# Half of a gate tile's products taken into the last tile of a recurrence, in four blocks

## The chip, the cores and the metric

The kernel runs on one core of a Trainium2 chip. The metric is the time of one execution in device microseconds; the kernel before took 1121.36 us, the median of three runs (1119.14 to 1122.92).

## The reference

One inference step of an encoder layer, for a prompt of 512 tokens and 8 samples of 16 new tokens (640 token columns in all, D = 1024):

```
h = RMSNorm(x);  proj = h @ w_in        # q, k, v, indexer, RWKV columns, gates ga and gb
z_a = attention(q, k, v, top-k mask from the indexer, T5 bias) @ w_att_out
rw  = RWKV-7 over time: S = S*decay - (S kk) b^T + v k^T ;  y = S r ;  GroupNorm(y), bonus, gate
z_b = rw @ w_rw_out
x   = x + (sigmoid(ga) * z_a + sigmoid(gb) * z_b) @ w_out
x   = x + relu(RMSNorm(x) @ w_ff1)^2 @ w_ff2 ;  y = RMSNorm(x)
```

All of it is in float32. A dense product is made from three passes on split factors: high x high, high x low, low x high.

## The kernel before

Everything is staged by hand: each engine has one list of instructions, and semaphores order the engines against each other. Channels lie on the 128 partitions and the 640 tokens along the columns. Weights stream in units of 4 x 128 columns (512 rows of a matrix by 128 outputs): SyncE loads a unit into `w_raw`, GpSimd splits it into `w_hi` and `w_lo` (`split`, L680, L681, L683, two slots each), TensorE multiplies it (`gemm`, L794 for 384 token columns and L795 for 256, in four blocks of 128 rows, each of three passes). Two units make one tile of 128 outputs.

The stages that matter here come one after the other:

- RWKV in `NT` = 5 tiles of 128 tokens. Each tile has two chunks of 64 tokens. For chunk c TensorE takes products of the state (`pe_from_state`), multiplies with a triangular inverse (`pe_u`), and gathers the state's sum (`pe_to_state`, `pe_u_to_state`); VectorE then adds and scales the state (`dve_state`), and the second chunk's `pe_from_state` waits for that. ScalarE copies `g` and `u` between the steps (`act_g`, `act_u`). At the end of a tile `pe_outputs` makes y; VectorE centres it (`dve_y_centre`), ScalarE squares it, VectorE makes the variance and, behind ScalarE's root, the reciprocal root (`dve_y_root`, L2291), and GpSimd multiplies y with it (`norm_y`, L712).
- In tiles 0 to 3 the work of the following tile stands between these steps on TensorE. In the last tile (i = 4) there is none. There TensorE also turns the values of the attention (`vT`) into token rows, for the samples (`v_new`) and the prompt (`v_prompt`), and turns y of tile 3 (`pe_y_turn`).
- Attention in `STEPS` = 16 steps d, woven with the 16 units of the two merge gates' first tiles: logits of step d, the first unit of gate tile d (`U_GATE + 2*d`), transposed probabilities of step d - 1, the second unit, weighted values of step d - 1. On VectorE the top-k rounds (L2109, L2115) are spread over the steps.

Two orders written into the code matter. GpSimd splits the units `U_GATE` and `U_GATE + 1` before RWKV begins, but `U_GATE + 2` and all behind it only after `norm_y` of the last tile:

```
            norm_y(NT - 1)
            ...
            for d in range(STEPS):
                split_units(U_GATE + 2 * d + 2, U_GATE + 2 * d + 4)
```

And VectorE, in step 0, takes both reductions of the logits (`reduced`, L2378) before the variance of the last y (`dve_y_var`), and two top-k rounds before the root:

```
                if d == 0:
                    dve_y_var(NT - 1)
                ...
                topk_rounds(done_rounds, early)
                if d == 0:
                    dve_y_root(NT - 1)
```

PSUM: `acc` has two halves of two banks each, `acc[:, 0, :]` and `acc[:, 1, :]`; gate tiles are summed in `tile_acc[1]`, which lies in the second half, logits in the first. `wk` has four banks.

Of the kernel before, what the change touches and what calls it, by code (L numbers as in the profile page):

```python
# [23 lines left out]
ACT = mybir.ActivationFunctionType  # L24


D, SEQ, NB, DSEQ, PAST = 1024, 512, 8, 16, 512
TS = NB * DSEQ
T = SEQ + TS
P = 128  # L30
# [5 lines left out]
NT = T // P  # L36
# [9 lines left out]
COLUMNS = (slice(0, 3 * P), slice(3 * P, T))  # L46
UNIT = 4 * P
WIN_TILES = 25
U_GATE = 2 * WIN_TILES
# [58 lines left out]
RAW, SPLIT = 4, 2  # L108
# [206 lines left out]
def build(nc, dram):  # L315
# [8 lines left out]
    w_hi = at("w_hi", 8, [P, SPLIT, UNIT], F32R)  # L324
    w_lo = at("w_lo", 12, [P, SPLIT, UNIT], F32R)
    h_hi = at("h_hi", 16, [P, KD, T], F32R)
    h_lo = at("h_lo", 36, [P, KD, T], F32R)
# [21 lines left out]
    vT = at("vT", 129, [P, T])  # L349
# [5 lines left out]
    ident, mean_d, head_sum, head_mean = (const1[:, n * P:(n + 1) * P] for n in range(4))  # L355
# [61 lines left out]
    v_new = at("v_new", W0 + 50.8125, [DSEQ, NB, P])  # L417
# [29 lines left out]
    with ExitStack() as ctx:  # L447
# [3 lines left out]
        acc = ctx.enter_context(nc.psum_tensor("acc", [P, 2, 1024], F32))  # L451
# [3 lines left out]
        tile_acc = [acc[:, n, A0:A0 + T] for n in range(2)]  # L455
# [324 lines left out]
        def _(pe):  # L780
            mm, tr = nc.tensor.matmul, nc.tensor.transpose

            def gemm(u, out, first, last, x_hi, x_lo, k0, slot=None, each=None, his=w_hi, los=w_lo):

                pe.wait_ge(w_split, u + 1)
                s = u % SPLIT if slot is None else slot
                for b in range(4):
                    if each is not None:
                        sems, base_ = each
                        pe.wait_ge(sems[b % len(sems)], base_ + b // len(sems) + 1)  # L790
                    w_h, w_l = his[:, s, b * P:(b + 1) * P], los[:, s, b * P:(b + 1) * P]
                    for n, (w_, x_) in enumerate(((w_h, x_hi), (w_h, x_lo), (w_l, x_hi))):
                        go, end = first and b == 0 and n == 0, last and b == 3 and n == 2
                        mm(out[:, 0:CUT], w_, x_[:, k0 + b, 0:CUT], start=go, stop=end)  # L794
                        done = mm(out[:, CUT:T], w_, x_[:, k0 + b, CUT:T], start=go, stop=end)  # L795
                done.then_inc(w_used, 1)
# [250 lines left out]
            def pe_from_state(i, c, a):  # L1047

                t = TILE_AT[i]
                pe.wait_ge(fv_mm, i + 1)  # L1050
                pe.wait_ge(state_set, 2 * t + c + 1)
                for j in range(4):
                    for p in range(2):
                        done = lone(wk[half(c), p, (4 * a + j) * HD:(4 * a + j + 1) * HD], ar[half(p), j, t, a, half(c)],
                                    state[half(p), j, :], False)
                if a == 0:
                    done.then_inc(g_mm, 1)
# [20 lines left out]
            def pe_to_state(i, c):  # L1078

                t = TILE_AT[i]  # L1080
                for j in range(4):
                    for p in range(2):
                        at_ = t * P + HD * p
                        lone(wk[half(p), 3, j * HD:(j + 1) * HD], kt[half(c), j, at_:at_ + HD], vt[half(c), j, at_:at_ + HD], j == 0)

            def pe_u_to_state(i, c):

                t = TILE_AT[i]
                pe.wait_ge(u_set, g_sets(i) + c + 1)
                for j in range(4):  # L1090
                    for p in range(2):
                        at_ = t * P + HD * p
                        done = lone(wk[half(p), 3, j * HD:(j + 1) * HD], bt[half(c), j, at_:at_ + HD], u_sb[half(c), 4 * p + j, :],
                                    False)
                done.then_inc(state_mm, 1)

            def pe_outputs(i):

                pe.wait_ge(u_set, g_sets(i + 1))
                if i:  # L1100
                    pe.wait_ge(state_mm, 2 * i)
                for j in range(4):
                    for c, p in QUADRANTS:
                        done = lone(wk[half(c), p, (4 + j) * HD:(5 + j) * HD], br[i % 2][half(c), 4 * p + j, 1, :],
                                    u_sb[half(c), 4 * p + j, :], False)
                done.then_inc(y_mm, 1)

            def pe_y_turn(i, out):

                pe.wait_ge(y_normed, i + 1)  # L1110
                for j in range(4):
                    done = tr(out[:, j * P:(j + 1) * P], ar[:, j, TILE_AT[i], 1, :], ident)
                done.then_inc(yt_mm, 1)
# [129 lines left out]
            pe.wait_ge(inv_set, 2 * stage(i, merges(i)))  # L1243
            pe_from_state(i, 0, 0)
            for b in range(NB):
                tr(acc[0:DSEQ, 1, b * P:(b + 1) * P], vT[:, SEQ + b * DSEQ:SEQ + (b + 1) * DSEQ], ident)
            for n in range(4):
                done = tr(acc[:, 0, n * P:(n + 1) * P], vT[:, n * P:(n + 1) * P], ident)
            done.then_inc(v_mm, 1)
            pe.wait_ge(turn_set, 3 * i + 3)  # L1250
            pe.wait_ge(yt_set, i - 1)
# [1 line left out]
            pe_from_state(i, 0, 1)  # L1253
            pe_to_state(i, 0)
            pe_u_to_state(i, 0)
            pe_from_state(i, 1, 0)
            pe.wait_ge(v_set, 1)
            pe_y_turn(i - 1, acc[:, 1, 0:512])
            pe_u(i, 1)
            pe_from_state(i, 1, 1)  # L1260
            pe_to_state(i, 1)
            pe_u_to_state(i, 1)
            pe_outputs(i)


            def gate_stat(j):
# [6 lines left out]
            def logits(d):  # L1273

                q, j = divmod(d, 4)
                w = MASK_W[q]
                if d:
                    pe.wait_ge(logit_set, unit(d, 0))
                else:
                    pe.wait_ge(rep_set, 2)  # L1280
                    pe.wait_ge(v_set, 2)
                if q and j == 0:
                    pe.wait_ge(mask_set, (0, 1, 2, 4)[q])
                out = [acc[:, 0, g * 512:g * 512 + w] for g in range(2)]
                for g in range(2):
                    mm(out[g], qT[half(g), j, q * P:(q + 1) * P], kT[half(g), 0:w], start=True, stop=False)  # L1286
                for g in range(2):
                    mm(out[g], ident_b[:], amask[:, MASK_AT[q]:MASK_AT[q] + w], start=False, stop=True).then_inc(logit_mm, 1)
# [62 lines left out]
            for d in range(STEPS):  # L1351
                logits(d)
                if d in NORM_AT:
                    pe.wait_ge(turned_set, turn_unit(d - 1, 0))
                    gate_stat(NORM_AT[d])
                if d:
                    pe.wait_ge(gate_read, d + SEED)
                else:
                    pe.wait_ge(yt_set, NT - 1)
                gemm(U_GATE + 2 * d, tile_acc[1], True, False, h_hi, h_lo, 0)  # L1360
                if d == 1:
                    pe_y_turn(NT - 1, wk[:, 3, :])
                if d >= S_FIRST:
                    sample_logits(d)
                if d:
                    if d in NORM_AT:
                        pe.wait_ge(gn_read, NORM_AT[d] + 1)
                    turn(d - 1)
                if d > S_FIRST:
                    sample_weigh(d - 1)  # L1370
                gemm(U_GATE + 2 * d + 1, tile_acc[1], False, True, h_hi, h_lo, 4)
                if d >= S_FIRST:
                    sample_turn(d)
                if d:
                    weigh(d - 1)
# [97 lines left out]
        def _(act):  # L1473
# [222 lines left out]
            def act_g(i, rows):  # L1696
                act.wait_ge(g_mm, g_sets(i) + rows.start // HD + 1)
                do(A(g_sb[rows].rearrange("q (p j) d -> q p (j d)", p=2), wk[rows, 0:2, 0:256], ACT.Copy), g_set)

            def act_u(i, c):  # L1700
                act.wait_ge(u_mm, g_sets(i) + c + 1)
                for p in range(2):
                    src = wk[half_a(c ^ p), 2, 4 * c * HD:4 * (c + 1) * HD]
                    do(A(columns(u_sb[half_a(c), 4 * p:4 * p + 4]), src, ACT.Copy), u_set if p else None)
# [15 lines left out]
            def act_y_turned(i, src):  # L1720
                act.wait_ge(yt_mm, i + 1)
                do(A(ar[:, :, TILE_AT[i], 0, :], src.rearrange("p (j c) -> p j c", j=4), ACT.Copy), yt_set)
# [52 lines left out]
            act_u(i, 0)  # L1775
            act.wait_ge(v_mm, 1)
            act.wait_ge(s_stored, 16 * NB // 2)
            do(A(v_new[:].rearrange("p b c -> p (b c)"), acc[0:DSEQ, 1, :], ACT.Copy), v_set)
            do(A(v_prompt[:].rearrange("p b c -> p (b c)"), acc[:, 0, 0:512], ACT.Copy), v_set)
            act_g(i, upper)  # L1780
            act_y_turned(i - 1, acc[:, 1, 0:512])
            act_u(i, 1)
            act.wait_ge(y_mm, NT)

            def tiles_a(x):
# [890 lines left out]
```

## Time and profile before

| | |
|---|---|
| median of three runs | 1121.36 us |
| the profiled execution, its own time | 1120.84 us |
| its span in the trace | 1119.1 us |
| TensorE busy | 1082.4 us, 97% of the span |
| VectorE, GpSimd, ScalarE busy | 708.9, 633.5, 396.4 us |
| mean granted TensorE clock | 0.987 of full |

Times in the trace count from the span's start, and 1.74 us of the execution's time lie outside the span. The granted clock has two levels, 1.00 (2.4 GHz) and 0.50 (1.2 GHz). A name such as `wk<-u_sb,bt` reads: into `wk`, from `u_sb` and `bt`. A matmul in 32-bit floats leaves two records, so eight in the code are sixteen in the trace.

### The profile page before, as it was taken

What the parts mean: (1) busy time and instruction counts of PE and PEld (TensorE: products, weight loads), DVE (VectorE), ACT (ScalarE), POOL (GpSimd) and SP (SyncE); (2) the same over time, 40 slices, a digit from 0 to 9 for tenths busy, and PEclk for the clock granted to TensorE, in tenths of its full rate; (3) what the DMA queues carried; (4) which work ended last, traced back from release to release, by engine and by line L of the source; (5) the groups of instructions that cost most, each with busy time, mean ns of one, the idle gap of its engine ahead of it and who ended that gap; (6) DMA issues with size and microseconds to landing.
All of it is one profiled execution on the core that took longest, in us unless ns stands there. A gap on an engine that the chain in (4) does not pass through costs nothing.

```text
span 1119.1 us, 23855 instructions
## 1 busy us (share of the span) xinstructions
PE 1082.4 (97%) x9685; PEld 1019.4 (91%) x9693; DVE 708.9 (63%) x1219; ACT 396.4 (35%) x756; POOL 633.5 (57%) x687
## 2 busy tenths in 40 slices
PE   8999999998898999999999999999999999999995
PEld 7977999987888898888899999999999999999995
DVE  7973779965666587672254335675467547745786
ACT  6343344533333433333331123332234224413453
POOL 7832476641322256433256665688568767866783
PEclk9999999999989899999999999999999999999998
DMA  7443532300100321222142223231322132213122
GB/s 254 106 85 64 96 115 66 121 21 2 41 3 8 124 95 57 76 76 76 48 151 76 76 76 105 74 93 50 105 79 72 58 106 92 78 37 113 47 76 95
DMA packets 48338, 89.30 MB, mean 80 GB/s; under 512 B 6728, under 2 KB 11216, under 8 KB 48048
## 3 DMA queue, kind: packets, MB, share of 16 engines
q1 hardware_dynamic: 43568, 77.88, 22.1%
q10 hardware_dynamic: 4672, 10.04, 4.5%
q8 instruction: 71, 1.16, 0.4%
q14 instruction: 27, 0.22, 0.1%
HBM read 80.06 MB, written 7.83 MB: 79 GB/s over the span
## 4 chain that ended last, share of the span: by engine, by line
PE 72%; DVE 19%; issue 4%; ACT 2%; POOL 2%; DMA 1%; SPq 0%; DVEq 0%; POOLq 0%; ACTq 0%
PE acc L794 19%; PE acc L795 12%; PE wk L1431 8%; PE acc L1431 7%; PE wk L794 6%; PE wk L795 4%; PE wk L954 2%; DVE hid_lo L2465 2%; PE acc L1004 1%; PE acc L1029 1%; PE wk L1313 1%; DVE invs L2253 1%; DVE xT L2052 1%; PE acc L1286 1%; DVE w_sum L2516 1%
## 5 line engine op out<-in xcount | busy, mean ns | idle before, releaser
L683 POOL TENSOR_TENSOR w_lo<-w_raw,w_hi 128x512 fp32r<-128x512 f32 x178 | 245.9, 1381 | 14.8
L680 POOL TENSOR_TENSOR w_hi<-w_raw,ones_w 128x32 fp32r<-128x32 f32 x178 | 60.2, 338 | 306.6 <-PE acc L795 248.9
L794 PE MATMUL acc<-h_hi,w_hi 128*128 128x384 f32 x424 | 150.7, 356 | 1.6 <-POOL w_lo L683 1.4
L794 PE MATMUL acc<-h_lo,w_hi 128*128 128x384 f32 x424 | 143.4, 338 | 0.0
L794 PE MATMUL acc<-h_hi,w_lo 128*128 128x384 f32 x424 | 143.3, 338 | 0.0
L681 POOL TENSOR_SCALAR w_hi<-w_raw 128x480 fp32r<-128x480 f32 x178 | 120.8, 679 | 0.1
L795 PE MATMUL acc<-h_hi,w_hi 128*128 128x256 f32 x424 | 118.4, 279 | 0.0
L795 PE MATMUL acc<-h_lo,w_hi 128*128 128x256 f32 x424 | 118.4, 279 | 0.0
L795 PE MATMUL acc<-h_hi,w_lo 128*128 128x256 f32 x424 | 118.4, 279 | 0.0
L794 PEld LDWEIGHTS acc<-h_hi,w_hi 128*128 128x128 f32 x424 | 79.8, 188 | 9.3 <-issue 5.1
L758 POOL TENSOR_TENSOR p_lo<-w_sum,p_hi 128x512 fp32r<-128x512 f32 x44 | 65.2, 1487 | 28.0 <-ACT p_hi L1961 28.0
L795 PEld LDWEIGHTS acc<-h_hi,w_hi 128*128 128x128 f32 x424 | 79.9, 188 | 0.4
L795 PEld LDWEIGHTS acc<-h_lo,w_hi 128*128 128x128 f32 x424 | 79.7, 188 | 0.0
L794 PEld LDWEIGHTS acc<-h_lo,w_hi 128*128 128x128 f32 x424 | 79.6, 188 | 0.0
L795 PEld LDWEIGHTS acc<-h_hi,w_lo 128*128 128x128 f32 x424 | 79.6, 188 | 0.0
L794 PEld LDWEIGHTS acc<-h_hi,w_lo 128*128 128x128 f32 x424 | 79.6, 188 | 0.0
L1930 ACT ACTIVATE squares<-scaled 128x640 f32<-128x640 f32 x32 | 23.7, 741 | 128.8 <-DVE scaled L2472 128.8
L730 POOL TENSOR_TENSOR merge<-br,e_masks 128x512 f32<-128x512 f32 x19 | 23.9, 1270 | 56.2 <-PE acc L1004 36.9
L2522 DVE TENSOR_TENSOR x<-x,wk 128x320 f32<-128x320 f32 x64 | 30.2, 485 | 28.2 <-PE wk L1431 27.6
L2522 DVE TENSOR_TENSOR x<-x,acc 128x320 f32<-128x320 f32 x64 | 30.1, 483 | 25.4 <-PE acc L1431 25.0
L1431 PE MATMUL wk<-hid_hi,p_hi 128*128 128x320 f32 x144 | 44.7, 310 | 1.4 <-DVE scaled L2472 1.3
L1431 PE MATMUL acc<-hid_hi,p_hi 128*128 128x320 f32 x144 | 44.7, 310 | 0.2
(459 smaller groups left out, 3134.3 us busy)
## 6 DMA issues: line engine op xcount, KB each, us to landing
w_raw<-w SPq DMA_DIRECT2D x178, 256.0 KB, 2.6
w_block<-w SPq DMA_DIRECT2D x64, 256.0 KB, 2.9
line_scratch<-line ACTq DMA_DIRECT2D x8, 384.0 KB
xT<-xT SPq DMA_DIRECT2D x4, 640.0 KB, 6.8
x<-xT ACTq DMA_DIRECT2D x1, 2560.0 KB, 9.1
bias_p<-line_scratch SPq DMA_DIRECT2D x8, 256.0 KB, 4.4
kc<-k_cache SPq DMA_DIRECT2D x8, 256.0 KB, 2.5
vc<-v_cache SPq DMA_DIRECT2D x8, 256.0 KB, 2.6
```

The lines of the kernel that those rows point to most:

```text
L680: nc.gpsimd.tensor_tensor(hi[:, s, 0:LEAD], w_raw[:, r, 0:LEAD], ones_w[:], ALU.mult).then_inc(w_high, 1)
L681: nc.gpsimd.tensor_scalar(hi[:, s, LEAD:], w_raw[:, r, LEAD:], 1.0, 1.0, ALU.mult, ALU.mult).then_inc(w_high, 1)
L683: nc.gpsimd.tensor_tensor(lo[:, s, :], w_raw[:, r, :], hi[:, s, :].bitcast(F32), ALU.subtract).then_inc(w_split, 1)
L730: nc.gpsimd.tensor_tensor(merge[n % 2][:], br[i % 2][:, :, 0, :], over_heads(m, NH), ALU.mult).then_inc(merge_set, 1)
L758: nc.gpsimd.tensor_tensor(lo, factor(FACTORS[k % PRODUCTS][0]), hi.bitcast(F32), ALU.subtract).then_inc(p_split, 1)
L794: mm(out[:, 0:CUT], w_, x_[:, k0 + b, 0:CUT], start=go, stop=end)
L795: done = mm(out[:, CUT:T], w_, x_[:, k0 + b, CUT:T], start=go, stop=end)
L954: return mm(out, lhsT, rhs, start=start, stop=True, skip_group_check=True)
L1431: done = mm(out, w_[:, b * P:(b + 1) * P], x_[:, b, x, :], start=first and b == 0 and m == 0, stop=b == PAIRS - 1 and m == 2, skip_group_c ...
L1930: A(squares[:, r, :], scaled[:, r, :], ACT.Square).then_inc(hid_sq, 1)
L2465: V.tensor_tensor(hid_lo[:, j, lo:hi, :].rearrange("p n t -> p (n t)"), src, hid_hi[:, j, lo:hi, :].rearrange("p n t -> p (n t)").bitcast( ...
L2522: V.tensor_tensor(x, x, product_banks(quarter, g)[FACTORS[n][2]], op).then_inc(out_read, 1)
```

## The change

The first unit of the first gate tile (`U_GATE`) is no longer multiplied in step 0 of the attention. Its four blocks are a new function, and its calls stand inside the last RWKV tile: one after the first chunk's `pe_u_to_state`, one before the second chunk's `pe_u_to_state`, two behind `pe_outputs`. The prompt's values are turned after the second chunk's `pe_from_state`, no longer before the first `pe_u`; the second chunk's `pe_to_state` comes before them; y of tile 3 is turned after the last `pe_from_state`. Because the gate tile now holds the second half of `acc`, values and y are turned into the first half.

```diff
+            def first_gate_block(b):
+
+                pe.wait_ge(w_split, U_GATE + 1)
+                s = U_GATE % SPLIT
+                w_h, w_l = w_hi[:, s, b * P:(b + 1) * P], w_lo[:, s, b * P:(b + 1) * P]
+                for n, (w_, x_) in enumerate(((w_h, h_hi), (w_h, h_lo), (w_l, h_hi))):
+                    for cols in COLUMNS:
+                        done = mm(tile_acc[1][:, cols], w_, x_[:, b, cols], start=b == 0 and n == 0, stop=False)
+                if b == 3:
+                    done.then_inc(w_used, 1)
...
             for b in range(NB):
-                tr(acc[0:DSEQ, 1, b * P:(b + 1) * P], vT[:, SEQ + b * DSEQ:SEQ + (b + 1) * DSEQ], ident)
-            for n in range(4):
-                done = tr(acc[:, 0, n * P:(n + 1) * P], vT[:, n * P:(n + 1) * P], ident)
+                done = tr(acc[0:DSEQ, 0, b * P:(b + 1) * P], vT[:, SEQ + b * DSEQ:SEQ + (b + 1) * DSEQ], ident)
             done.then_inc(v_mm, 1)
...
             pe_u_to_state(i, 0)
+            first_gate_block(0)
             pe_from_state(i, 1, 0)
+            pe_to_state(i, 1)
             pe.wait_ge(v_set, 1)
-            pe_y_turn(i - 1, acc[:, 1, 0:512])
+            for n in range(4):
+                done = tr(acc[:, 0, n * P:(n + 1) * P], vT[:, n * P:(n + 1) * P], ident)
+            done.then_inc(v_mm, 1)
             pe_u(i, 1)
             pe_from_state(i, 1, 1)
-            pe_to_state(i, 1)
+            pe_y_turn(i - 1, acc[:, 0, 512:1024])
+            first_gate_block(1)
             pe_u_to_state(i, 1)
             pe_outputs(i)
+            for b in range(2, 4):
+                first_gate_block(b)
...
                     pe.wait_ge(v_set, 2)
+                    pe.wait_ge(yt_set, NT - 1)
...
                 if d:
                     pe.wait_ge(gate_read, d + SEED)
-                else:
-                    pe.wait_ge(yt_set, NT - 1)
-                gemm(U_GATE + 2 * d, tile_acc[1], True, False, h_hi, h_lo, 0)
+                    gemm(U_GATE + 2 * d, tile_acc[1], True, False, h_hi, h_lo, 0)
...
-            do(A(v_new[:].rearrange("p b c -> p (b c)"), acc[0:DSEQ, 1, :], ACT.Copy), v_set)
+            do(A(v_new[:].rearrange("p b c -> p (b c)"), acc[0:DSEQ, 0, :], ACT.Copy), v_set)
+            act_g(i, upper)
+            act_u(i, 1)
+            act.wait_ge(v_mm, 2)
             do(A(v_prompt[:].rearrange("p b c -> p (b c)"), acc[:, 0, 0:512], ACT.Copy), v_set)
-            act_g(i, upper)
-            act_y_turned(i - 1, acc[:, 1, 0:512])
-            act_u(i, 1)
+            act_y_turned(i - 1, acc[:, 0, 512:1024])
```

On TensorE in the last RWKV tile, from the first chunk's `pe_u_to_state` (`wk<-u_sb,bt`) to the second chunk's `pe_u` (`wk<-g_sb,invs`), this stands before:

```order
L954 MATMUL wk<-u_sb,bt 64x64 x8
L954 MATMUL wk<-state,ar 64x64 x8
L1112 MATMUL acc<-const_75,ar 128x128 x4
L1065 MATMUL wk<-g_sb,invs_117 64x64 x8
L954 MATMUL wk<-state,ar 64x64 x8
```

and this now:

```order
L954 MATMUL wk<-u_sb,bt 64x64 x8
L1115 MATMUL acc<-h_hi,w_hi 128x384
L1115 MATMUL acc<-h_hi,w_hi 128x256
L1115 MATMUL acc<-h_lo,w_hi 128x384
L1115 MATMUL acc<-h_lo,w_hi 128x256
L1115 MATMUL acc<-h_hi,w_lo 128x384
L1115 MATMUL acc<-h_hi,w_lo 128x256
L954 MATMUL wk<-state,ar 64x64 x8
L954 MATMUL wk<-vt,kt 64x64 x8
L1270 MATMUL acc<-const_75,vT 128x128 x4
L1065 MATMUL wk<-g_sb,invs_117 64x64 x8
L954 MATMUL wk<-state,ar 64x64 x8
```

A block of six gate products came in ahead of the second chunk's first product with the state, and the turn of y (L1112) gave its place to the state's sum (`wk<-vt,kt`) and the turn of the prompt's values (L1270).

On TensorE between `pe_outputs` (`wk<-u_sb,br`) and step 0's logits (`acc<-kT,qT`, then the mask) this stands before:

```order
L954 MATMUL wk<-u_sb,br_115 64x64 x16
L1286 MATMUL acc<-kT,qT 128x128 x2
L1288 MATMUL acc<-amask,ident_b 128x128 x2
L794 MATMUL acc<-h_hi,w_hi 128x384
L795 MATMUL acc<-h_hi,w_hi 128x256
```

and now, from the last block's first product on:

```order
L1115 MATMUL acc<-h_hi,w_hi 128x384
L1115 MATMUL acc<-h_hi,w_hi 128x256
L1115 MATMUL acc<-h_lo,w_hi 128x384
L1115 MATMUL acc<-h_lo,w_hi 128x256
L1115 MATMUL acc<-h_hi,w_lo 128x384
L1115 MATMUL acc<-h_hi,w_lo 128x256
L1303 MATMUL acc<-kT,qT 128x128 x2
L1305 MATMUL acc<-amask,ident_b 128x128 x2
L794 MATMUL acc<-h_hi,w_hi 128x384
L795 MATMUL acc<-h_hi,w_hi 128x256
```

Two blocks (twelve products) stand between the outputs and the logits, and only one unit of the gate tile, not two, stands behind the logits.

## Rows read from the trace of the kernel before

**Rows 1.** The page: engines' busy time, span share, instructions.

```profile
PE 1082.4 (97%) x9685; PEld 1019.4 (91%) x9693; DVE 708.9 (63%) x1219; ACT 396.4 (35%) x756; POOL 633.5 (57%) x687
```

**Rows 2.** Waits of TensorE from 386 to 620 us: total us, times, longest.

```profile
PE wk L1336 <- DVE prob_s L2386: 1.2, 2, 0.8
```

**Rows 3.** Timeline of TensorE: start, duration, operation, idle before it with its releaser.

```profile
350.43 1.10 PE L954 MATMUL wk<-u_sb,br 64*64 64x64 f32 x32
...
364.94 0.60 PE L1248 MATMUL acc<-const,vT 128*128 128x128 f32 x4
365.46 0.62 PE L1065 MATMUL wk<-g_sb,invs 64*64 64x64 f32 x13
...
367.03 0.68 PE L954 MATMUL wk<-u_sb,bt 64*64 64x64 f32 x16
368.79 0.68 PE L954 MATMUL wk<-state,ar 64*64 64x64 f32 x16 [1.08 <-DVE state L2264]
369.40 0.65 PE L1112 MATMUL acc<-const,ar 128*128 128x128 f32 x4
370.15 0.69 PE L1065 MATMUL wk<-g_sb,invs 64*64 64x64 f32 x10
...
373.86 1.97 PE L954 MATMUL wk<-u_sb,br 64*64 64x64 f32 x32
```

**Rows 4.** The same timeline, gate products and logits.

```profile
378.72 0.34 PE L794 MATMUL acc<-h_hi,w_hi 128*128 128x384 f32 x1
...
379.60 0.34 PE L794 MATMUL acc<-h_hi,w_hi 128*128 128x384 f32 x1
...
384.09 0.49 PE L1286 MATMUL acc<-kT,qT 64*128 64x128 f32 x4
384.51 0.28 PE L1288 MATMUL acc<-amask,ident_b 128*128 128x128 bf16 x2
385.93 0.41 PE L794 MATMUL acc<-h_hi,w_hi 128*128 128x384 f32 x1 [1.13 <-POOL w_lo L683]
```

**Rows 5.** Timeline of VectorE.

```profile
375.87 0.69 DVE L2271 TENSOR_REDUCE y_mean<-wk 128x8 f32<-128x512 f32 x1 [1.24 <-PE wk L954]
...
377.41 0.28 DVE L2378 CUSTOM_DVE_ANT_0 logit<-acc,bias_p 128x128 f32<-128x128 f32 x1
...
381.11 0.54 DVE L2115 MATCH_REPLACE8 score<-max,score 128x384 f32<-128x384 f32 x1
381.97 0.17 DVE L2291 TENSOR_TENSOR y_tmp<-y_var,y_rs 128x8 f32<-128x8 f32 x1 [0.32 <-ACT y_rs L1718]
```

**Rows 6.** Timeline of ScalarE.

```profile
364.16 0.59 ACT L1698 ACTIVATE g_sb<-wk 64x512 f32<-64x512 f32 x1 [3.14 <-PE wk L954]
...
378.24 1.28 ACT L1800 ACT_TABLE_LOAD   x1
...
381.73 0.21 ACT L1718 ACTIVATE y_rs<-y_var 128x8 f32<-128x8 f32 x1
```

**Rows 7.** Timeline of GpSimd.

```profile
382.61 1.04 POOL L712 TENSOR_TENSOR ar<-ar,y_rs 128x512 f32<-128x512 f32 x1 [20.55 <-DVE y_rs L2295]
...
384.51 1.27 POOL L683 TENSOR_TENSOR w_lo<-w_raw,w_hi 128x512 fp32r<-128x512 f32 x1
```

**Rows 8.** Windows of 1 us; the third value from the end is the granted clock.

```profile
342.00:343.00 1.00, 0.21 (x7) 0.24 (x9) 0.94 (x3) 0.00 (x0) 0.00 (x0) 1.00 0.00 0
343.00:344.00 1.00, 1.00 (x29) 1.00 (x27) 0.87 (x2) 0.20 (x1) 0.00 (x0) 0.51 0.00 0
...
346.00:347.00 1.00, 1.00 (x35) 1.00 (x31) 0.00 (x0) 0.60 (x2) 0.82 (x1) 0.79 0.00 0
...
370.00:371.00 1.00, 0.90 (x22) 0.85 (x23) 0.00 (x0) 0.70 (x2) 0.00 (x0) 0.66 1.02 389
...
377.00:378.00 1.00, 1.00 (x7) 1.00 (x7) 0.91 (x5) 0.41 (x1) 0.00 (x0) 0.93 0.95 336
...
386.00:387.00 1.00, 1.00 (x7) 1.00 (x8) 0.96 (x4) 0.00 (x0) 0.92 (x2) 1.00 0.21 49
```

## The prediction

> **What bounds the kernel now.** I read the page first. TensorE is busy for 97% of the span [rows 1], so a change pays only where TensorE stands still or runs below full clock. Then the waits behind this place: from 386 to 620 us TensorE's largest wait has 1.2 us in total [rows 2]. Hence a shift of TensorE at 386 us reaches the end of the program undiminished, and the question is when the first product of the second gate tile starts, 385.93 us before [rows 4].
>
> The timeline around the last RWKV tile shows three losses. TensorE idles 1.08 us before the second chunk's product with the state, for VectorE's state [rows 3]. It idles 1.13 us before the second gate tile, for GpSimd's split [rows 4]. And between them it is slow: the granted clock falls at about 370.3 us (the slice 370 to 371 has 0.66) and is back by about 377.1 (0.93 in the next slice shown) [rows 8]; the same 32 records of `pe_outputs` take 1.97 us there and 1.10 us in the tile before [rows 3].
>
> The second idle time is the one that decides. Before 385.93 there stands a chain on three other engines. The last y's mean starts on VectorE at 375.87, the logits are reduced from 377.41, the second top-k round ends at 381.65 (381.11 + 0.54), the root's correction starts at 381.97 after ScalarE's root at 381.73 + 0.21 [rows 5, 6]. GpSimd scales y at 382.61, then splits the unit `U_GATE + 2`, whose low part ends at 385.78 [rows 7]. TensorE starts 0.15 us later. So what the change is worth is what it does to this chain, not how many products it takes out of TensorE's way.
>
> **The change, part by part.** Nothing is removed or added in work: 24 products of a gate unit, 8 transposes and 8 small products stand in another place. No transfer is touched; the loads behind the gate units feed splits that come after `U_GATE + 2`, so their start doesn't matter here.
>
> *Prompt values out of the way.* Four transposes cost 365.46 - 364.94 = 0.52 us ahead of the first `pe_u`. Its input is copied at 364.16 + 0.59 = 364.75, so it can start at 364.94 [rows 3, 6]. All behind moves up by 0.52 us: the second chunk's product with the state may start at 368.27.
>
> *Block 0.* One block is 379.60 - 378.72 = 0.88 us [rows 4]. It follows `pe_u_to_state` (16 records, 0.61 us start to start, as 369.40 - 368.79) and lies inside the wait for the state of 1.08 us [rows 3]. I cost it at nothing; without that cover it would cost 0.88 us.
>
> *The second chunk.* From 368.27: product with the state 0.61, state's sum 0.61, prompt transposes 0.52, which puts the second `pe_u` at 370.01 instead of 370.15. Its g is copied by about 369.6 (0.59 us of copy behind the product) and doesn't bind. Three such groups took 367.03 - 365.46 = 1.57 us at full clock [rows 3], so `pe_u` and the next product take two thirds, 1.05. The turn of y takes 0.60 (the row has 0.65 with its tail), block 1 takes 0.88, `pe_u_to_state` 0.61. The outputs then start at 373.15.
>
> *The clock.* The row shows a fall about 1.5 us after an idle time of 1.08 us among small products, and a fall at 343.0 right after a slice in which TensorE was busy for 0.21 us [rows 8]. With dense products in that idle time I take the clock as full through the tile. Then the outputs take 1.10 us and end at 374.25, and y's mean starts 1.58 us earlier than before, at 374.29.
>
> *Blocks 2 and 3.* They stand between outputs and logits. The logits start at 373.15 + 1.03 (the outputs without their tail of 0.07) + 1.76 = 375.94 and take 0.42 + 0.28 us [rows 4], so the reduction starts at about 376.69. VectorE keeps its order: the reductions stand ahead of the variance and wait although y's mean is done by 375.85. Here 0.86 us of the 1.58 is given back; the reduction gains only 0.72. Behind it the top-k rounds end at 380.93. The root's correction waited 0.32 us for ScalarE before [rows 5]; ScalarE's load for the exponentials (1.28 us) [rows 6] waits for the reduced logits too but no longer for the square, and its root is done at about 380.9. So the correction starts at about 380.96, 1.0 us earlier, and with it GpSimd's scaling, split, and TensorE's second gate tile: 384.93.
>
> *What is late next.* TensorE has one gate unit less behind the logits. It begins the second unit at 376.5, ends it 3.53 us later (four blocks), takes the next logits (0.7) and stands still from 380.7 to 384.9: 4.2 us instead of 1.13. The 3.5 us that the blocks save come out as waiting for GpSimd.
>
> *The clock after that wait.* No row has 4.2 us of idle time inside the kernel. The bounds are these. After 1.13 us of idle time amid dense products the clock stayed full (1.00 at 386) [rows 4, 8]; this gives 0. After the idle time before 343 it was half until 346.4 (0.79 in slice 346), 3.4 us; in the tile in question it was half for 6.8 us [rows 8]. At half clock half of the work is lost, so 1.7 or 3.4 us. An idle time four times 1.13 us is nearer to the rows with a fall. I take the shorter stretch, of which a little may lie in the idle time: 1.5 us.
>
> The Trainium skill, "TensorE: Matmul & The Clock Gate", section "HAM oscillation — how this bites in real kernels", tells of a kernel whose product bursts are parted by waits and says that the clock falls in each wait and each next burst starts at half. By that rule the wait that grows here costs clock, and the sum is 1121.3; without it 1119.8. The trace here agrees for the idle time before 343 us and not for the one before 385.93 us.
>
> *The sum.* The profiled execution took 1120.84 us (span 1119.1 and 1.74 outside), 0.52 below the median of 1121.36. 1120.84 - 1.0 + 1.5 = 1121.3 us. That is the median again.
>
> **Rivals.**
>
> *The clock doesn't fall after the wait.* For it speaks the full clock at 386 us. It gives 1120.84 - 1.0 = 1119.8 us.
>
> *It falls for the longer stretch.* 1120.84 - 1.0 + 3.4 = 1123.2 us.
>
> *The clock falls in the RWKV tile all the same.* Most of what stands there is still small products and transposes. Then 4.24 us of work (370.01 to 374.25) takes 1.97 / 1.10 = 1.8 times as long and the outputs end at 377.6; blocks 2 and 3 and the logits put the reduction at 380.1, 2.65 us later than before, and the correction 2.4 us later. With 1.5 us for the clock after the wait it is 1120.84 + 3.9 = 1124.7 us: slower. It decides if the fall comes before about 370.6 us and lasts until the outputs; against it speaks that block 0 fills the only idle time of that stretch.
>
> *GpSimd doesn't hold the second gate tile.* Were the split of `U_GATE + 2` done in time, TensorE would go on at 380.7, 5.2 us earlier: 1115.6 us. It needs the split ahead of the last scaling of y, and GpSimd's list has it behind; I keep it for a chain read wrongly.
>
> **How the numbers follow.** Half clock for about one stretch after the wait (1120.8 to 1122, with 1121.3 the middle) has 0.5, no fall 0.2, the longer fall 0.12, the fall in the tile 0.1, no hold by GpSimd 0.04; 0.04 stays for the spread of single runs (1119.14 to 1122.92 before). About 0.3%, 3.4 us, is what a measurement here can tell from no change: below 1118.0 lies only the last rival and some of the spread, 0.06; above 1124.7 most of the fall in the tile and some spread, 0.09. The range 1119.2 to 1123.4 holds the first three cases, 0.82.
>
> **What would show it.** Right: no idle time before the second chunk's product with the state beyond 0.3 us; clock 1.00 through the tile; outputs in about 1.1 us; y's mean about 1.6 us earlier but the reduction only 0.7, with VectorE idle between them for the logits; GpSimd's last scaling about 1 us earlier; TensorE waiting some 4 us for `w_lo` before the second gate tile, and a half clock soon after. Wrong: the wait at the second gate tile under 2 us (then the chain runs otherwise than I read it), the clock at half in the tile, or at full after the wait.

## The result, and the profile after

The changed kernel took 1125.03 us, the median of ten runs (1123.49 to 1125.35), beside 1121.45 us for ten of the kernel before; the ratio is 1.0025 with a 95% interval of 1.0015 to 1.0034. It is slower by 0.25%, 1.7 to 3.8 us. The forecast was 1121.3 us in a range of 1119.2 to 1123.4: too low, and its range missed the time. The profiled execution took 1125.09 us with a span of 1123.3 us. Single slow runs, far above the rest of their kernel's (1494.83 us and more), are left out of the medians and ratios below.

TensorE after, from the last RWKV tile's first product to the turn of the last y in step 1 (start, duration, operation, idle before it; each row of a gate block, `acc<-h,w` in x2, is two products, one per column group, since these leave one record each):

```profile
363.37 2.08 PE L954 MATMUL wk<-vt,kr 64*64 64x64 f32 x64
...
369.33 0.56 PE L1115 MATMUL acc<-h_hi,w_hi 128*128 128x384 f32 x2
...
370.47 0.51 PE L954 MATMUL wk<-state,ar 64*64 64x64 f32 x10
...
375.51 1.15 PE L954 MATMUL wk<-u_sb,br 64*64 64x64 f32 x32 [0.16 <-PE wk L954]
376.59 0.55 PE L1115 MATMUL acc<-h_hi,w_hi 128*128 128x384 f32 x2
...
378.54 0.49 PE L1303 MATMUL acc<-kT,qT 64*128 64x128 f32 x4
...
383.18 0.28 PE L1305 MATMUL acc<-amask,ident_b 128*128 128x128 bf16 x2
387.41 0.66 PE L794 MATMUL acc<-h_hi,w_hi 128*128 128x384 f32 x1 [3.94 <-POOL w_lo L683]
387.87 0.41 PE L795 MATMUL acc<-h_hi,w_hi 128*128 128x256 f32 x1
...
393.59 0.60 PE L1123 MATMUL wk<-const,ar 128*128 128x128 f32 x4
```

Block 0 lies where TensorE idled for 1.08 us before [rows 3]; no wait is left there. The outputs take 1.15 us, at full clock. Blocks 2 and 3 and the logits follow, then the second unit, and then TensorE stands still for 3.94 us where it stood 1.13 us [rows 4]. The unit behind it takes from 387.41 to 393.59, 6.18 us; at full clock it takes 3.6 (the table below).

VectorE after: y's mean, the reduction of the logits, the root's correction.

```profile
376.70 0.69 DVE L2287 TENSOR_REDUCE y_mean<-wk 128x8 f32<-128x512 f32 x1 [0.41 <-PE wk L954]
...
379.35 0.29 DVE L2394 CUSTOM_DVE_ANT_0 logit<-acc,bias_p 128x128 f32<-128x128 f32 x1 [1.03 <-PE acc L1305]
...
383.46 0.17 DVE L2307 TENSOR_TENSOR y_tmp<-y_var,y_rs 128x8 f32<-128x8 f32 x1 [0.28 <-ACT y_rs L1733]
```

ScalarE after: the load for the exponentials, and the root of the last y.

```profile
379.73 1.28 ACT L1816 ACT_TABLE_LOAD   x1 [0.68 <-DVE least L2394]
...
383.22 0.21 ACT L1733 ACTIVATE y_rs<-y_var 128x8 f32<-128x8 f32 x1
```

GpSimd after: the scaling of the last y, and the low part of the second gate tile's first unit.

```profile
384.10 1.04 POOL L712 TENSOR_TENSOR ar<-ar,y_rs 128x512 f32<-128x512 f32 x1 [19.92 <-DVE y_rs L2311]
...
386.00 1.27 POOL L683 TENSOR_TENSOR w_lo<-w_raw,w_hi 128x512 fp32r<-128x512 f32 x1
```

These answer to [rows 5 to 7]. VectorE now waits 1.03 us for the logits, which come behind two blocks, and everything down to the split follows from it: 4.11 us from the reduction to the correction (4.56 before), 0.64 to the scaling as before, then the split, and TensorE 0.14 us behind it.

Windows of 1 us after (the first share is TensorE's busy time, the third value from the end the granted clock):

```profile
370.00:371.00 1.00, 1.00 (x25) 0.77 (x25) 0.33 (x1) 0.00 (x0) 0.00 (x0) 1.00 1.08 315
377.00:378.00 1.00, 1.00 (x9) 1.00 (x8) 0.93 (x3) 0.00 (x0) 0.00 (x0) 1.00 0.49 152
386.00:387.00 1.00, 0.00 (x0) 0.00 (x0) 0.94 (x3) 0.00 (x0) 1.00 (x1) 0.66 0.00 0
388.00:389.00 1.00, 1.00 (x6) 1.00 (x5) 0.97 (x6) 0.27 (x1) 0.92 (x2) 0.50 0.55 141
...
393.00:394.00 1.00, 1.00 (x9) 1.00 (x8) 0.97 (x2) 0.00 (x0) 0.10 (x1) 0.93 0.00 0
```

The tile runs at full clock where it was at half before [rows 8]; the clock falls inside the wait instead, while TensorE does nothing, and is at half for all but the last products of the second gate tile's first unit.

The absolute times need a warning: the tile begins at 363.37 us, and it began at 361.25 before, although no instruction ahead of it differs. In the kernel before, the same two marks are

```profile
361.25 2.08 PE L954 MATMUL wk<-vt,kr 64*64 64x64 f32 x64
...
389.53 0.60 PE L1112 MATMUL wk<-const,ar 128*128 128x128 f32 x4
```

so the stretch between them went from 28.28 to 30.22 us. Behind it lie 729.6 us before and 729.7 us after (the span less the second mark). Of the 4.2 us between the two spans, 1.94 lie in the stretch, 2.12 ahead of it, and 0.1 behind.

### The profile page after: what moved, and what is told of

The parts are those of the page before. It is cut to its first block, busy times and chain, and to the rows that moved or that the text cites. A ratio compares the mean times of both kernels' runs of the same rounds, so it can differ in the third digit from the quotient of the medians.

```text
span 1123.3 us, 23853 instructions
## 1 busy us (share of the span) xinstructions
PE 1085.8 (97%) x9685; PEld 1021.0 (91%) x9693; DVE 704.3 (63%) x1219; ACT 396.8 (35%) x756; POOL 634.6 (56%) x687
## 4 chain that ended last, share of the span: by engine, by line
PE 77%; DVE 16%; issue 3%; ACT 2%; POOL 1%; DMA 1%; SPq 0%; DVEq 0%; POOLq 0%; ACTq 0%
PE acc L794 21%; PE acc L795 14%; PE wk L1446 8%; PE acc L1446 7%; PE wk L794 6%; PE wk L795 4%; PE wk L954 2%; DVE hid_lo L2481 2%; PE acc L1004 1%; DVE invs L2269 1%; PE wk L1330 1%; DVE xT L2068 1%; PE acc L1303 1%; PE acc L1029 1%; DVE w_sum L2532 1%
```

## The experiments

All are read by the same marks. The table gives, in us from the tile's first product (`wk<-vt,kr`): the start of the outputs, of y's mean, of the reduction of the logits, of the second gate tile; then the duration of that tile's first unit (to the turn of y), and the stretch; and the median of the runs with the ratio to the kernel before on the same chip. Each row's stretch comes from one profiled execution; kernels that ran on different chips are best compared by the ratio.

| kernel | outputs | mean | reduction | 2nd tile | unit | stretch | median, ratio (95%) |
|---|---|---|---|---|---|---|---|
| before | 12.61 | 14.62 | 16.16 | 24.68 | 3.60 | 28.28 | 1121.45 |
| before_again | 11.30 | 12.49 | 14.03 | 22.54 | 5.15 | 27.70 | 1120.78, 0.9989 (0.9977 to 1.0001) |
| the change | 12.14 | 13.33 | 15.98 | 24.04 | 6.18 | 30.22 | 1125.03, 1.0025 (1.0015 to 1.0034) |
| after_again | 12.15 | 13.33 | 16.00 | 24.05 | 6.20 | 30.26 | 1123.71, 1.0023 (1.0012 to 1.0035) |
| e1_split_first | 12.14 | 13.33 | 15.98 | 22.12 | 5.17 | 27.29 | 1119.35, 0.9983 (0.9971 to 0.9995) |
| e2_busy_wait | 12.15 | 13.33 | 16.00 | 24.09 | 3.59 | 27.67 | 1122.24, 0.9997 (0.9981 to 1.0013) |
| e3_two_blocks | 12.15 | 13.33 | 14.87 | 23.38 | 6.35 | 29.73 | 1121.49, 1.0005 (0.9991 to 1.0018) |
| e4_turns_only | 11.27 | 12.45 | 13.99 | 22.51 | 5.13 | 27.65 | 1120.69, 1.0003 (0.9991 to 1.0015) |
| e8_block0 | 11.27 | 12.45 | 13.99 | 22.50 | 5.13 | 27.63 | 1121.62, 1.0002 (0.9987 to 1.0018) |
| e5_released | 12.14 | 13.33 | 15.98 | 20.24 | 3.63 | 23.88 | 1117.41, 0.9964 (0.9952 to 0.9975) |
| e7_block0_split_first | 11.27 | 12.45 | 13.99 | 20.58 | 3.63 | 24.22 | 1117.08, 0.9965 (0.9953 to 0.9978) |
| e6_released_before | 11.31 | 12.50 | 14.04 | 20.99 | 3.63 | 24.61 | 1119.52, 0.9995 (0.9975 to 1.0014) |
| e9_released_again | 12.14 | 13.33 | 15.98 | 20.25 | 3.63 | 23.87 | 1116.97, 0.9956 (0.9942 to 0.9971) |
| e10_released_before_again | 12.52 | 14.53 | 16.07 | 23.71 | 3.63 | 27.34 | 1119.99, 0.9985 (0.9967 to 1.0003) |

Behind the stretch every profile has 729.4 to 729.8 us. Ahead of it lie 357.7 to 363.9 us, in kernels whose instructions there are the same.

My theory after the result (A) was that the wait for GpSimd's split decides where the second gate tile starts, and that this wait now costs clock; the rival (B) that the loss lies ahead of the tile, where 2.1 us were missing.

**The split ahead of the scaling (e1_split_first).** In the changed kernel:

```diff
-            norm_y(NT - 1)
+            split_units(U_GATE + 2, U_GATE + 3)
+            norm_y(NT - 1)
+            split_units(U_GATE + 3, U_GATE + 4)
```

> The changed kernel, with GpSimd's split of the second gate tile's first unit ahead of its last scaling of y. Theory A (the split behind the scaling sets the start of the second gate tile, and the wait for it costs clock): the wait of 3.94 us shrinks to about 2 us, since ScalarE's copy of the first gate tile (done at 385.4 in the changed kernel's trace) ends last then; the tile starts about 1.9 us earlier, and if the clock stays full another 2.6 us come back: 1120.5 to 1123.1 us. Rival B (the loss lies before this place: the changed kernel is 2.1 us late at 361 us already, where nothing was changed): 1125 us less the 1.9 us alone, with the same late start of the last RWKV tile.

TensorE's waits from 355 to 420 us in this kernel:

```profile
PE acc L797 <- ACT gt L1812: 2.0, 1, 2.0
```

The wait fell from 3.9 to 2.0 us and its releaser is ScalarE's copy of the first gate tile, as expected; the second tile starts 1.92 us earlier. The clock still fell (unit 5.17 us). The stretch lost 2.9 us, the median 5.7, which is below what either theory gave: with a fall both give about 1123 us. The profiled run, 1122.13 us, is the slowest of its twelve, and what the median lost beyond the stretch stays open. The late start that B names is there (363.34 us ahead of the tile), so this run doesn't decide about B. That the split's place held the tile is shown.

**TensorE kept busy in the wait (e2_busy_wait).** Sixteen products that nobody reads:

```diff
+                if d == 1:
+                    for n in range(16):
+                        mm(wk[:, 2, :], h_hi[:, n % KD, 0:P], h_hi[:, n % KD, 0:512], start=True, stop=True)
```

> The changed kernel, with 16 products of 128 x 512 into an unused bank, whose results nobody reads, ahead of the second gate tile, inside the wait of 3.94 us (16 x 0.22 = 3.5 us). Theory A (the wait costs clock: the unit behind it took 6.2 us in place of 3.6): the clock stays full and the unit takes 3.6 us, 1125.0 - 2.6 = 1122.4 us. Rival B (the loss lies elsewhere): the unit may run at full clock, but the median stays at 1125.0 within 0.7 us.

TensorE in this kernel, the added products and the marks behind them, and two windows of it:

```profile
383.70 3.92 PE L1375 MATMUL wk<-h_hi 128*128 128x512 f32 x16
387.88 0.41 PE L794 MATMUL acc<-h_hi,w_hi 128*128 128x384 f32 x1 [0.26 <-POOL w_lo L683]
...
391.46 0.60 PE L1123 MATMUL wk<-const,ar 128*128 128x128 f32 x4
```

```profile
387.00:388.00 1.00, 0.74 (x4) 0.34 (x3) 0.93 (x4) 0.00 (x0) 1.00 (x3) 1.00 0.00 0
388.00:389.00 1.00, 1.00 (x8) 1.00 (x8) 0.96 (x4) 0.00 (x0) 0.92 (x2) 1.00 0.30 33
```

The second tile starts where it did (24.09 us), the clock is full, and the unit takes 3.59 us: 2.6 us less than with the change. The median is 1122.24 us; A gave 1122.4, B 1125.0. The intervals of the two ratios lie apart (0.9981 to 1.0013 here, 1.0015 to 1.0034 with the change). Useless work in the wait makes the kernel faster, which shows that the clock was a price of the wait: the 2.6 us of the unit.

**Where the blocks stand (e3_two_blocks, e4_turns_only, e8_block0).** In e3 blocks 2 and 3, in e8 blocks 1 to 3, in e4 all four stand behind step 0's logits; the rest is as changed. For e4:

```diff
-            first_gate_block(0)
...
-            first_gate_block(1)
...
-            for b in range(2, 4):
-                first_gate_block(b)
...
+                if d == 0:
+                    for b in range(4):
+                        first_gate_block(b)
```

> The changed kernel, with the third and fourth block behind step 0's logits in place of ahead of them. Theory A: the logits are reduced about 1.1 us earlier (right behind y's mean), the second gate tile starts about 0.7 us earlier, the wait falls to about 3.2 us and still costs clock: 1124.3 us. If the clock should stay full, 1121.8 us. Rival B: 1125.0 us.

> The changed kernel with all four blocks behind step 0's logits: the turns, the state's sum and the banks stay as changed, the RWKV tile has no gate products. Theory A: the idle time of about 1.1 us before the second chunk is back and the clock may fall in the tile as before the change; the wait before the second gate tile is about 1 us and costs no clock: 1121 to 1122 us, as the kernel before. Rival B (turns and banks cost the time, not the blocks): 1124 to 1125 us.

> The changed kernel with block 0 alone in the RWKV tile, blocks 1 to 3 behind step 0's logits, GpSimd's order as it was. Theory A: the second gate tile starts 22.5 us into the stretch as in the kernel before at full clock, since the chain of y is the same; TensorE is free at 20.3 and waits 2.2 us; a clock fall there is likely, stretch 26.1 us without and 27.7 to 28.7 with it: 1121 to 1122 us, as before the change. Rival B (a block inside the tile saves its 0.9 us): start at 21.6.

TensorE's largest wait in the three, in this order:

```profile
PE acc L794 <- POOL w_lo L683: 3.5, 1, 3.5
```

```profile
PE acc L794 <- POOL w_lo L683: 1.7, 1, 1.7
PE wk L954 <- DVE state L2279: 1.1, 1, 1.1
```

```profile
PE acc L794 <- POOL w_lo L683: 2.6, 1, 2.6
```

The columns of the table price each block. Block 0 costs nothing: with it (e8) and without any (e4) the outputs start at 11.27 us and the second tile at 22.5; the 0.88 us that it saves behind the logits come out as a longer wait (2.6 us in place of 1.7), so e8's rival, a start at 21.6, fails. Block 1 costs 12.14 - 11.27 = 0.87 us of the outputs' start. Blocks 2 and 3 delay the reduction by 15.98 - 14.87 = 1.11 us and the second tile by 24.04 - 23.38 = 0.66 us. Together the second gate tile starts 1.5 us later with the blocks (24.04) than without them at full clock (22.51), and the wait ahead of it grows from 1.7 to 3.9 us. Turns and banks alone cost nothing (e4 is at the time of before), so e4's rival falls. In all three the clock fell in or behind the wait (units of 5.13 to 6.35 us); for e4 theory A had a wait of about 1 us without a fall, which was wrong. In e3 A gave 1124.3 us and the median is 1121.49: it lies 3.5 us below the change's while its one profile saves only 0.5 us in the stretch. That difference stays open.

**The two kernels once more (before_again, after_again).**

> The kernel before once more, for a second profile. What is read is the stretch from the last RWKV tile's first product to the turn of the last y in step 1 (28.28 us in the first profile of before, 30.22 in that of the change), what lies ahead of it (361.25 and 363.37 us) and behind it (729.5 and 729.7 us). Theory A (the changed kernel is slower in that stretch alone, and all else is where the clock happens to fall ahead of it): behind it 729.6 again, ahead of it anything between 357 and 364, the stretch between 26.1 us (clock full throughout) and 28.3. Rival B (the change shifts work ahead of the stretch): ahead of it 361.2 again within 0.5 us.

> The changed kernel once more, for a second profile. Theory A: the wait before the second gate tile is 3.9 us again and the clock falls behind or in it whatever came before; the stretch is 29.2 to 30.7 us, ahead of it 357 to 364. Rival B: ahead of it 363.4 again within 0.5 us. A stretch under 28 us would speak against the clock's part in A.

TensorE in the second profile of the kernel before, and three windows of it:

```profile
371.43 0.68 PE L954 MATMUL wk<-state,ar 64*64 64x64 f32 x16 [1.08 <-DVE state L2264]
...
386.43 0.41 PE L794 MATMUL acc<-h_hi,w_hi 128*128 128x384 f32 x1 [1.73 <-POOL w_lo L683]
```

```profile
374.00:375.00 1.00, 1.00 (x27) 0.81 (x23) 0.00 (x0) 0.30 (x1) 0.00 (x0) 1.00 0.17 40
...
387.00:388.00 1.00, 1.00 (x6) 1.00 (x5) 0.96 (x6) 0.24 (x1) 0.92 (x2) 0.56 0.56 164
388.00:389.00 1.00, 1.00 (x6) 1.00 (x5) 0.96 (x3) 0.64 (x4) 0.42 (x1) 0.50 0.26 98
```

and TensorE at the second gate tile in the second profile of the change:

```profile
386.78 0.66 PE L794 MATMUL acc<-h_hi,w_hi 128*128 128x384 f32 x1 [3.94 <-POOL w_lo L683]
```

In before_again it is the same program and the same idle time of 1.08 us, and this time the clock stays full behind it; it falls behind the wait for the split instead. So the fall in the tile, on which the prediction's step "The clock" rested, is no fixed property of the kernel before: its chain reaches the second gate tile at 24.68 us in one execution and at 22.54 in the other. The changed kernel repeats itself: 30.26 us, the wait 3.94 us again, at half clock behind it. Ahead of the stretch lie 363.89 us (before_again) and 362.73 (after_again), not 361.2 and 363.4: B falls. Where the clock falls ahead of the tile differs between executions of the same instructions. One window of 1 us of the first profile of before, and the same of the change:

```profile
282.00:283.00 1.00, 1.00 (x44) 1.00 (x43) 0.02 (x1) 0.00 (x0) 1.00 (x2) 1.00 0.28 97
```

```profile
282.00:283.00 1.00, 1.00 (x26) 1.00 (x24) 0.10 (x1) 0.00 (x0) 1.00 (x2) 0.50 0.18 65
```

The products there run at full clock in the one and at half in the other. Added up over all such windows ahead of the tile, TensorE is at half clock for 13.6 us in the first profile of before and for 17.1 us in that of the change. The 3.4 us more at half lose half of their work, 1.7 of the 2.1 us between the two profiles; 0.4 us stay open. Over the 14 profiles this time at half goes with the length ahead of the tile: 3.4 us at half in the shortest (357.7 us, e3), 17.1 us in the seven longest (363.3 to 363.9 us).

**Releasing the second gate tile (e5_released, e7_block0_split_first, e6_released_before, and once more e9 and e10).** e5 is the changed kernel with three orders turned; e6 is the kernel before with the same; e7 is e8 with e1's split.

```diff
+            split_units(U_GATE + 2, U_GATE + 4)
             norm_y(NT - 1)
...
                 if d == 0:
+                    gate_out(0)
                     act_y_root(NT - 1)
...
                 topk_rounds(done_rounds, early)
-                if d == 0:
-                    dve_y_root(NT - 1)
                 for g in range(2):
                     normalized(d, g, prob[:, (2 * d + g) % 4, 0:w])
+                if d == 0:
+                    dve_y_root(NT - 1)
```

> The changed kernel with three orders turned: GpSimd splits both units of the second gate tile ahead of its last scaling of y, ScalarE copies the first gate tile out ahead of the root of the last y, and VectorE corrects that root behind the first probabilities. Theory A (the blocks save only waiting as long as the chain of y stands ahead of the second gate tile): the wait falls from 3.9 us to under 1 us, the clock stays full, the second gate tile starts about 20.6 us into the stretch and the stretch is about 24.3 us, 6 us less than with the change: 1119 us. Rival B: the chain's other work (the probabilities of step 0, the turn of y) is late instead and the stretch stays over 27 us: 1122 us or more.

> The changed kernel with block 0 alone in the RWKV tile (blocks 1 to 3 behind step 0's logits), and GpSimd's split of the second gate tile's first unit ahead of its last scaling of y. Theory A (block 0 lies inside a wait and costs nothing; blocks 1 to 3 lengthen the chain to y and the logits): outputs start about 11.3 us into the stretch in place of 12.1, the logits are reduced at 14.0 in place of 16.0, the second gate tile starts at about 21 without a wait of a microsecond: stretch 24.6 us, 1119 us. If block 0 costs its 0.88 us, both come that much later.

> The kernel before with the three orders of the released version (both splits of the second gate tile ahead of the last scaling of y, the first gate tile copied out ahead of the root, the root corrected behind the first probabilities), and no block in the RWKV tile. Theory A (the hold by GpSimd is what costs, and the blocks pay only once it is gone): without a clock fall in the tile TensorE reaches the second gate tile about 21.3 us into the stretch and doesn't wait, stretch about 24.9 us, 1 us more than the released version with blocks; with a fall in the tile about 27. Rival B (the blocks are what made the released version fast): stretch 27.5 us or more without a fall, and the median at that of before.

> The released version with the four blocks, once more and on one chip with the next kernel. Theory A (with the waits gone and block 0 in the tile's idle time the clock stays full in the stretch whatever came before): stretch 23.9 us again within 0.3, times within about 4 us of each other, median 1117 to 1118 us.

> The released version without the blocks, once more, beside the one with them. Its first run left open whether the blocks pay. Theory A: they do, by 0.7 us of the stretch (24.6 against 23.9) and where the clock falls in the tile's idle time of 1.1 us by 2 to 3 us more: median 1 to 2 us above the version with blocks, times spread over 6 us or more. Rival: the same median within 0.5 us.

GpSimd in e5: both low parts of the second gate tile's units, then the scaling.

```profile
376.78 1.29 POOL L683 TENSOR_TENSOR w_lo<-w_raw,w_hi 128x512 fp32r<-128x512 f32 x1
...
380.99 1.29 POOL L683 TENSOR_TENSOR w_lo<-w_raw,w_hi 128x512 fp32r<-128x512 f32 x1
382.92 1.04 POOL L712 TENSOR_TENSOR ar<-ar,y_rs 128x512 f32<-128x512 f32 x1 [0.64 <-DVE y_rs L2314]
```

TensorE in e5 at the second gate tile, and e7's largest wait:

```profile
380.30 0.28 PE L1307 MATMUL acc<-amask,ident_b 128*128 128x128 bf16 x2
380.74 0.44 PE L796 MATMUL acc<-h_hi,w_hi 128*128 128x384 f32 x1 [0.15 <-ACT gt L1811]
```

```profile
PE acc L797 <- ACT gt L1812: 0.7, 1, 0.7
```

The wait is gone (0.15 us), the clock stays full, and the stretch is 23.88 us, 6.3 less than with the change; the median is 1117.41 us, 0.36% under the kernel before. e7 reaches the same with block 0 alone. Both came out some 1.6 to 1.9 us under the 1119 us that A gave, whose stretch was right within about 0.4 us. The forecast took the saving off the median of 1125.03 us; after_again, on the chip of e5 and e7, has 1123.71, and from there e5 is 6.3 us lower (its stretch 6.4) and e7 6.6 (its stretch 6.0).

e7 and e1 differ only in the place of blocks 1 to 3. Inside the tile and ahead of the logits (e1) they cost 3.1 us of the stretch (27.29 against 24.22): 1.5 in the start of the second tile, which waits for ScalarE's copy there, and 1.5 in the clock behind that wait.

Without the blocks the first run was inconclusive (e6: stretch 24.61 us, as A had it; median beside that of before, as rival B had it). On one chip with e9 the medians are 1119.99 and 1116.97 us, 3.0 apart, where A gave 1 to 2 and its rival 0.5; the intervals of their ratios overlap a little, but eight of e10's twelve runs are slower than the slowest of e9 (1118.84 us). The profile shows what e10 can lose. The outputs in e10 and one window of it:

```profile
371.33 0.68 PE L956 MATMUL wk<-state,ar 64*64 64x64 f32 x16 [1.08 <-DVE state L2267]
...
376.31 1.97 PE L956 MATMUL wk<-u_sb,br 64*64 64x64 f32 x32
```

```profile
373.00:374.00 1.00, 1.00 (x30) 1.00 (x26) 0.00 (x0) 0.61 (x2) 0.00 (x0) 0.50 0.89 229
```

and in e9:

```profile
373.90 1.15 PE L956 MATMUL wk<-u_sb,br 64*64 64x64 f32 x32 [0.16 <-PE wk L956]
```

```profile
373.00:374.00 1.00, 0.84 (x21) 0.67 (x21) 0.21 (x1) 0.15 (x1) 0.00 (x0) 1.00 0.02 4
```

In e10 the idle time in the tile was followed by the fall again, at 2.7 us of the stretch (27.34 against 24.61 in e6). With block 0 in that idle time none of nine profiles has a fall in the tile, without it two of five; that block 0 prevents the fall is likely from this, not proven. So block 0 pays once the next thing isn't held. Blocks 1 to 3 add little: e5 has all four and e7, with fewer orders turned, only block 0, and they differ by 0.34 us of the stretch and not clearly in the median.

## Why the prediction was wrong

*What binds, and the mechanism: right.* The chain from y over VectorE's reduction, ScalarE's root and GpSimd's scaling and split sets the second gate tile; block 0 is free; the reduction waits behind blocks 2 and 3; the saved products come out as a wait (forecast 4.2 us, measured 3.94) with half clock in it and behind it.

*The chain's gain, -1.0: too much.* It is 24.68 - 24.04 = 0.64 us against the first profile. Counted from the tile's first product, y's mean came 1.29 us earlier (forecast 1.58) and the reduction 0.18 (forecast 0.72). The outputs start 0.84 us behind `pe_u_to_state` where I had 0.61, since TensorE waits for its own last signal (0.16 us in the row); blocks, logits and the signal to VectorE take 0.3 us more than their rows added up; VectorE made up 0.45 us behind the reduction, where I had 0.28.

*The clock after the wait, 1.5: too little.* It cost 6.18 - 3.60 = 2.6 us. The stretch at half clock was the longer kind, 6.8 us (386.3 to 393.1), of which 1.1 lay in the wait. I gave that 0.12 and took the shorter one without a reason: the rows that I had show one of each length (3.4 and 6.8 us) [rows 8]. In the runs the length went with the wait: 6.8 us in the three profiles with a wait of 3.5 or 3.9 us, 3.4 us in the four with 1.7 to 2.6. These two terms make the stretch 28.28 - 1.0 + 1.5 = 28.78 forecast against 30.22 measured, 1.44 us short. By them alone the forecast had been 1122.7 us, in the range.

*The step that failed is "The clock".* I booked full clock in the tile as the change's gain, and with it the second gate tile 1.0 us earlier. before_again has full clock there without the change: its wait for the state is followed by no fall. Against such an execution the blocks make the second gate tile not earlier but 1.5 us later (24.04 against 22.54). In its stretch each of the two profiles of the kernel before has one fall, in the tile or behind the wait for the split, and the stretch is 28.28 or 27.70 us. Both profiles of the changed kernel have theirs in the longer wait, and it lasts for 6.8 us, which costs 2.6 us where I booked 1.5. So the change costs 1.9 to 2.6 us in the stretch, where I had forecast 0.5.

*The base.* I added the sum to one execution of 1120.84 us, 0.6 us below the median of ten (1121.45). The part ahead of the tile differs by up to 6.2 us between executions of the same instructions (357.7 to 363.9), so one execution was uncertain by more than any term, and the range, made of the terms, was too narrow. Of the 3.8 us between the forecast and the profiled run, 1.4 lie in the two terms above and 2.1 ahead of the tile. The interval of the ratio is 1.7 to 3.8 us for the change, and 1.3 to 3.9 us in after_again; the 1.9 to 2.6 us of the stretch lie inside both. Whether the change costs anything beyond the stretch isn't settled.

*The rivals.* The fall in the tile (1124.7 us) gave nearly the time measured, but by what did not happen: the clock was full there in both profiles of the change. That GpSimd doesn't hold the second gate tile was rightly held for unlikely; e1 and e5 show that it does hold it.

The Trainium skill ("TensorE: Matmul & The Clock Gate", section "HAM oscillation — how this bites in real kernels") tells of waits between bursts of products that put the clock to half, so that each next burst starts at half. The three profiles with a wait of 3.47 or 3.94 us ahead of the second gate tile agree: its first product already takes 0.66 us, against 0.41 at full clock. In the four with 1.7 to 2.6 us the clock falls too, but only 0.1 to 0.8 us after the burst has begun at full clock; before 343 us, where the prediction saw the rule borne out, it is 0.2 us after. With 1.13 us or less ahead of the second gate tile no profile has a fall there.

## What to carry to other kernels

Before work is moved into a gap, ask what the engine waits for after it: if that comes from another engine's chain, the moved work only lengthens a wait, and if it stands ahead of that chain's source it lengthens the chain too. First turn the order that holds the next piece (here GpSimd's split behind an unrelated scaling), then fill the gaps. A clock level seen in one profile is one draw: take the forecast's base from several executions, or forecast only the stretch that the change touches; and ask of each gain whether the kernel before has it too in another execution.

## What the runs showed that I had not expected

An idle time of 1.1 us among small products was followed by half clock in two profiles (the first of before, and e10) and by full clock in three (before_again, e4, e6). The first of these three had the same program ahead of it and in it as the first profile of before; what decides between the two isn't shown. TensorE also waits for its own signal: `pe_outputs` starts 0.16 us behind its predecessor's end in the rows of the change and of e9.
